# Moving the gated DeltaNet's steps in a hand-ordered schedule, and one reload to the end of it

## The chip, the cores and the metric

The kernel runs on one core of one Trainium2 chip. The metric is the device time of one execution in microseconds (us). Engines are named as in the profile: PE is TensorE's matmuls, PEld its weight loads, DVE is VectorE, ACT is ScalarE, POOL is GpSimd, SP is the queue that loads the weights.

## The reference

Two layers over 256 tokens of width 2048, in float32. Layer 0 is forgetting attention beside a convolution module; layer 1 is a gated DeltaNet; each is followed by a SwiGLU layer. The change touches layer 1 alone:

```
proj = h @ w_in                      # q, k: 16 heads; v, z: 32 heads of 128
qkv = silu(causal_depthwise_conv(qkv, short_conv))
q = l2_normalize(q) * 128 ** -0.5;  k = l2_normalize(k)
o = chunk_gated_delta_rule(q, k, v, g, beta)   # needs the inverse of a unit
                                               # lower triangular matrix per chunk
o = rms_norm(o, o_norm) * silu(z)
h = h + o @ w_out                    # w_out has 4096 rows
```

## The kernel before

**The stream of groups.** The whole network is a stream of groups. One group makes 512 columns of one projection: four chunks of 512 rows of weights, and in each chunk PE runs 16 products with the upper part of the weights (`w_hi`, 512 columns, L1811) and 16 with the rest (`w_lo`, 256 columns, L1804). ACT rounds the raw weights to `w_hi` (L562), DVE subtracts to get `w_lo` (L959), each in two halves per chunk. At the end of a group ACT copies half of each PSUM row block to `tmp` (L569), DVE adds it to the other half (L965), and that frees the block for the next group.

**The sets.** The DeltaNet's heads are worked in four sets of 4 query/key and 8 value heads (set `j`, pairs `a` of heads). Set `j` is woven into the six groups that follow its own projections: sets 0 to 2 into `in1` (z0, z1 of this set, then q, k, v0, v1 of the next; a hardware loop over its later rounds), set 3 into `in1_last` (z0, z1 and four groups of `out1`, whose lower half of the input are sets 0 and 1). The segment `out1b` then takes sets 2 and 3 from `hs[0]`, chunk 0 and 1 from set 2, chunk 2 and 3 from set 3.

**The order.** Each engine has a generator (`gdn_pe`, `gdn_dve`, `gdn_act`, `gdn_pool`) that is advanced by ticks, 24 per group and engine, 144 per set. `yield from upto(clock, n)` puts what follows at tick n+1. So a number in these calls is a place in that engine's in-order queue, six to a chunk; it is no time. The engines then wait for each other by semaphores. DVE and ACT prepare the weights of a chunk ahead, so their ticks come in the queue beside the splits of the next chunk; in the last chunk of a group the ticks lie between the sums (`in_turn`).

**The steps of a set.** (1) POOL waits for the last outputs of the set before, stores them (`og_save`), waits for that, and loads the rows of `L` and `I` (L1635) by broadcast; it masks them (`affine_select`, L1645) and clears `Xb` and `XTb`, which lie where the L2 norm's squares (`qk_sq`) were. (2) DVE multiplies k and then q by their L2 factors (L1447, semaphore `l2_dve`). (3) PE makes the key products (L1953, L1954), ACT the exponentials of `L` (L896), DVE the product (L1455, L1457), PE the score products (`scores`, L2036) and DVE the product with `I` (L1467). (4) When all four pairs of `L` are done, POOL stores its diagonal blocks and loads them as `Lb` (L1662); DVE inverts them (`invert`, from tick 41). (5) PE transposes the values (L1971), DVE multiplies them by beta into `vb` (L1478). (6) The inverse goes back through DRAM into `XT`, DVE transposes it into `X` (L1486); then come the products that join the blocks (Y5, Z5, Y6, Z6; L1981), the solution for the two halves (U0, P, V1) and the output (O, L2022 and on). (7) ACT sums the output's squares (L930) and takes Ln and Exp (L935, L937), DVE scales into `os` (L1517, with one copy of the norm per head), PE transposes (L2030), DVE multiplies by gain and z into `zs` (L1524).

**The reload.** The outputs of sets 0 to 2 lie in DRAM and come back: sets 0 and 1 into `qk_in` for `out1`, set 2 into `og_old`, set 3 stays in `zs`. ACT rounds them (`og_upper`, L602), DVE subtracts (`og_lower`, L1034), PE waits for `og_ready`. `og_old` lies in the space of `Xb` and `XTb` and is loaded behind the inverse of set 3; its two halves are copied in chunks 1 and 2 of the last group of `in1_last`.

Of the kernel before, what the change touches and what calls it, by code (L numbers as in the profile page):

```python
# [13 lines left out]
P = 128  # L14
T = 256
# [135 lines left out]
def trunk(nc, x, norm_mix0, w_in0, fgate_bias0, conv_w0, conv_b0, conv_ln_g0, conv_ln_b0, w_out0,  # L151
# [14 lines left out]
    with ctx:  # L166
# [145 lines left out]
        og_old_in = sem("og_old_in")  # L312
# [110 lines left out]
        def pool_program(pool):  # L423
# [83 lines left out]
            def visit(here, before, kc):  # L507
# [24 lines left out]
                if s.deltanet:  # L532
# [11 lines left out]
                    if b == len(s.groups) - 1:  # L544
                        for _ in steps[0]:
                            pass
            walk(pool, visit)


        def scalar_program(act):  # L550
# [89 lines left out]
            def visit(here, before, kc):  # L640
# [233 lines left out]
        def gdn_act(act, j):  # L874
# [39 lines left out]
            for a in range(SQ):  # L914
                yield from upto(clock, 95 + a)
                y_copy(act, j, a, P_Y5)
            for a in range(SQ):
                yield from upto(clock, 105 + a)
                y_copy(act, j, a, P_Y6)
            for t, tk, need in ((0, 113, P_U0), (1, 121, P_V1)):  # L920
# [5 lines left out]
            for a in range(SQ):  # L926
                yield from upto(clock, 125 + a)
# [5 lines left out]
            yield from upto(clock, 130)  # L933
# [18 lines left out]
        def vector_program(dve):  # L952
# [135 lines left out]
            def visit(here, before, kc):  # L1088
# [10 lines left out]
                if s.name == "out1b" and here.starts:  # L1099
                    og_lower(6, 2, zs)  # L1100
                taps = before is not None and before.b in before.s.conv_of
                for c in range(NCH):
# [15 lines left out]
                    if s.name == "in1_last" and b == 5 and c in (1, 2):  # L1118
                        og_lower(3 + c, 1, og_old)
# [321 lines left out]
        def gdn_dve(dve, j):  # L1441
# [28 lines left out]
            for n in range(N_TICKS):  # L1470
                next(inverse)
                yield from upto(clock, clock[0] + 1)
            assert next(inverse, None) is None
            for a in range(SQ):
                yield from upto(clock, 76 + a)
                dve.wait_ge(gd_pe[a], NP * j + P_VT)
                beta = gate_b[:, :, bass.ds(SV * j + 2 * a, 2)].rearrange("p t b -> p b t")
                nc.vector.tensor_tensor(vb[:, 2 * a:2 * a + 2], aux[a][:].rearrange("p (b t c) -> p b t c", b=2, t=TT),  # L1478
                                        beta.unsqueeze(3).to_broadcast([P, 2, TT, P]), ALU.mult).then_inc(gd_dve[a], 1)
            yield from upto(clock, 85)  # L1480
            dve.wait_ge(xd_in, 64 * j + 64)
            dve.wait_ge(gd_pool, NO * j + O_XZERO)
            for r in range(4):
                yield from upto(clock, 85 + r)
# [3 lines left out]
            for a in range(SQ):  # L1488
                yield from upto(clock, 99 + a)
# [12 lines left out]
            for a in range(SQ):  # L1502
                yield from upto(clock, 109 + a)
# [3 lines left out]
            for a in range(SQ):  # L1507
                yield from upto(clock, 117 + a)
# [4 lines left out]
            for a in range(SQ):  # L1513
                yield from upto(clock, 133 + a)
# [4 lines left out]
            for a in range(SQ):  # L1519
                yield from upto(clock, 137 + a)  # L1520
# [106 lines left out]
        def gdn_pool(pool, j):  # L1627
# [534 lines left out]
```

## Time and profile before

| what | value |
|---|---|
| median of 3 runs | 2876.73 us (2876.12 to 2880.29) |
| the profiled execution's own time | 2876.12 us |
| its span, first to last instruction | 2874.6 us |
| mean granted TensorE clock | 0.983 |
| PE busy | 2761.7 us, 96% |
| DVE, ACT, POOL busy | 66%, 49%, 19% |

The four sets lie between about 1260 and 2023 us of the span. In the timeline a row gives the start of a run of equal instructions, how long it lasted, and in brackets how long the engine stood still before it and what released it. Matmul rows overlap a little, since matmuls are pipelined.

### The profile page before, as it was taken

The numbers are of one execution on the slowest core, as the hardware profiler recorded it, in microseconds if no ns is written. First come the engines' busy times: TensorE is split into PE (matmuls) and PEld (weight loads), VectorE is DVE, ScalarE is ACT, GpSimd is POOL, SyncE is SP. The second block draws the span as 40 slices with busy tenths as digits, with TensorE's granted clock in tenths as the row PEclk, the third lists the DMA queues.
The fourth block names the chain that finished last, engine by engine and source line by source line (L and its number), as shares of the span: only waits on it lengthen the run. The fifth ranks groups of instructions, "written<-read, shape, count | busy, mean of one in ns | idle before, by whom it ended". The sixth has DMA issues, their size and how long they took to land. (4 is left out here: it accounts for less than half of the span.)

```text
span 2874.6 us, 43741 instructions
## 1 busy us (share of the span) xinstructions
PE 2761.7 (96%) x15925; PEld 2420.5 (84%) x15925; DVE 1888.9 (66%) x2476; ACT 1399.3 (49%) x2136; POOL 544.1 (19%) x508
## 2 busy tenths in 40 slices
PE   5999999999999999999999999989999999999997
PEld 5888788888888888887978878879888888888886
DVE  4699675655655557678679577775765555555555
ACT  3477544444444444464473563744454444444443
POOL 4001140211211215111020010120332112101114
PEclk8999999999999999999999999999999999999999
DMA  5454355556555555465355454563455555555553
GB/s 181 156 167 162 110 193 195 185 182 193 188 189 191 190 176 189 148 209 167 121 202 158 155 162 142 188 195 132 171 195 190 186 187 186 190 188 190 190 172 106
DMA packets 245816, 501.20 MB, mean 174 GB/s; under 512 B 10904, under 2 KB 11513, under 8 KB 244121
## 3 DMA queue, kind: packets, MB, share of 16 engines
q1 hardware_dynamic: 237232, 473.99, 50.2%
q0 software_dynamic: 5616, 24.75, 2.5%
q8 instruction: 96, 1.57, 0.2%
q10 hardware_dynamic: 2808, 0.38, 0.1%
q14 instruction: 64, 0.52, 0.1%
HBM read 491.64 MB, written 7.44 MB: 174 GB/s over the span
## 5 line engine op out<-in xcount | busy, mean ns | idle before, releaser
L959 DVE TENSOR_TENSOR w_lo<-raw,w_hi 128x1024 fp32r<-128x1024 f32 (+1 forms) x912 | 1149.8, 1296 | 724.9 <-ACT w_hi L562 723.6
L562 ACT ACTIVATE w_hi<-raw 128x1024 fp32r<-128x1024 f32 (+1 forms) x912 | 907.0, 1037 | 937.4 <-PE acc L1804 921.2
L1811 PE MATMUL acc<-xs,w_hi 128*128 128x512 f32 x5120 | 1293.2, 399 | 56.4 <-ACT w_hi L562 23.2
L1811 PEld LDWEIGHTS acc<-xs,w_hi 128*128 128x128 f32 x5120 | 941.7, 191 | 243.9 <-issue 31.4
L1804 PEld LDWEIGHTS acc<-xs,w_lo 128*128 128x128 f32 x5120 | 666.4, 191 | 36.3 <-DVE w_lo L959 5.8
L1804 PE MATMUL acc<-xs,w_lo 128*128 128x256 f32 x5120 | 689.9, 284 | 4.1 <-DVE w_lo L959 4.1
L1811 PE MATMUL acc<-hs,w_hi 128*128 128x512 f32 x1920 | 466.2, 391 | 3.9 <-ACT w_hi L562 3.9
L1811 PEld LDWEIGHTS acc<-hs,w_hi 128*128 128x128 f32 x1920 | 350.3, 188 | 71.0 <-ACT w_hi L562 4.7
L569 ACT ACTIVATE tmp<-acc 128x256 f32<-128x256 f32 x448 | 169.1, 382 | 281.3 <-PE acc L1804 217.8
L1804 PEld LDWEIGHTS acc<-hs,w_lo 128*128 128x128 f32 x1920 | 251.4, 191 | 12.5
L1804 PE MATMUL acc<-hs,w_lo 128*128 128x256 f32 x1920 | 255.3, 282 | 0.0
L494 POOL TENSOR_TENSOR ut<-gt,ut 128x1024 f32<-128x1024 f32 x22 | 52.9, 2405 | 837.7 <-DVE ut L1026 837.7
L965 DVE TENSOR_TENSOR ut<-acc,tmp 128x256 f32<-128x256 f32 x336 | 134.0, 420 | 104.6 <-ACT tmp L569 101.4
L472 POOL TENSOR_TENSOR xT<-xT,ut 128x256 f32 (+1 forms) x140 | 105.6, 776 | 507.8 <-DVE ut L965 507.8
L1053 DVE SCALAR_TENSOR_TENSOR gt<-ut,short_w,gt 128x255 f32<-128x255 f32 (+2 forms) x192 | 83.5, 498 | 0.2
L483 POOL TENSOR_TENSOR sq_acc<-sq_acc,sq_one 128x256 f32<-128x256 f32 x60 | 69.1, 1152 | 4.7
L502 POOL TENSOR_TENSOR hs<-ut,hs 128x1024 f32 (+1 forms) x22 | 68.3, 3104 | 5.3 <-POOL hs L499 5.3
L481 POOL TENSOR_TENSOR sq_one<-xT 128x256 f32 (+1 forms) x60 | 63.1, 1052 | 8.4 <-POOL sq_acc L483 4.6
L965 DVE TENSOR_TENSOR gt<-acc,tmp 128x256 f32<-128x256 f32 x96 | 38.3, 420 | 33.1 <-ACT tmp L569 31.8
L1026 DVE TENSOR_TENSOR ut<-ut,rstd 128x1024 f32<-128x1024 f32 x48 | 58.5, 1218 | 0.0
L1683 POOL DMA_DIRECT2D og_save<-zs x3 | 2.7, 913 | 259.8 <-DVE zs L1524 259.8
L1334 ACT ACTIVATE prod<-u_pad,conv_w 128x256 f32<-128x256 f32 x120 | 49.8, 497 | 2.1 <-DVE conv L1346 1.2
(288 smaller groups left out, 1641.6 us busy)
## 6 DMA issues: line engine op xcount, KB each, us to landing
raw<-in_w_in SPq DMA_DIRECT2D x136, 1024.0 KB, 5.2
raw<-in_w_gate SPq DMA_DIRECT2D x88, 1024.0 KB, 5.2
raw<-in_w_up SPq DMA_DIRECT2D x88, 1024.0 KB, 5.2
raw<-in_w_down SPq DMA_DIRECT2D x64, 1024.0 KB, 5.1
raw<-in_w_out SPq DMA_DIRECT2D x48, 1024.0 KB, 5.2
raw<-in_w_down SPq DMA_DIRECT2D x32, 768.0 KB, 4.5
L<-g_rows POOLq DMA_DIRECT2D x4, 1536.0 KB, 7.2
I<-g_rows POOLq DMA_DIRECT2D x4, 1536.0 KB, 11.6
```

The source lines that it names most:

```text
L472: nc.gpsimd.tensor_tensor(row, row, ut[:, m], ALU.add).then_inc(resid_added, 1)
L481: nc.gpsimd.tensor_tensor(sq_one[:], row, row, ALU.mult).then_inc(sq_made, 1)
L483: nc.gpsimd.tensor_tensor(sq_acc[:], sq_acc[:], sq_one[:], ALU.add).then_inc(sq_added, 1)
L502: nc.gpsimd.tensor_tensor(hb[:, bass.ds(4 * i, 4), 1, :], ut[:], hi.bitcast(F32), ALU.subtract).then_inc(h_ready, 1)
L562: nc.scalar.activation(w_hi[:, c % 2, k], raw[:, c, k], ACT.Copy).then_inc(hi_ready, 2 if kc == 1 else 1)
L569: nc.scalar.activation(tmp[:, m % 2], acc[:, m, T:2 * T], ACT.Copy).then_inc(tmp_ready, 1)
L959: nc.vector.tensor_tensor(w_lo[:, c % 2, k], raw[:, c, k], w_hi[:, c % 2, k].bitcast(F32), ALU.subtract).then_inc(lo_ready, 2 if kc == 1 e ...
L965: nc.vector.tensor_tensor(dst, acc[:, m, 0:T], tmp[:, m % 2], ALU.add).then_inc(acc_free, 1)
L1026: nc.vector.tensor_tensor(dst, dst, rstd[:].unsqueeze(1).to_broadcast([P, 4, T]), ALU.mult)\
L1053: last = nc.vector.scalar_tensor_tensor(gt[:, m, s:T], ut[:, m, 0:T - s], w, gt[:, m, s:T], ALU.mult, ALU.add)
L1804: last = mm(acc[:, m, T:2 * T], w_lo[:, c % 2, k, cols], r[:, kk, 0], start=False, stop=end, skip_group_check=True)
L1811: mm(acc[:, m, :], w_hi[:, c % 2, k, cols], r[:, kk], start=kk == 0, stop=end, skip_group_check=True)
```

## The change

The places of the steps in the queues move, and `og_old` gets another place in memory.

- The key products wait for both L2 multiplications (`2 * j + 2`); the score products of pair a stand right behind the key products of pair a + 2, three ticks earlier than before.
- POOL masks `I` right behind `L`; the wait for `l2_dve` now stands before the clearing of `Xb` and `XTb`.
- The transposes of the values go from ticks 73 to 76 to 46 to 49, their product with beta from DVE's 76 to 79 to 48 to 51, in between the steps of the inverse.
- Everything behind the inverse moves three ticks forward (DVE's transposes of `X` one, the scaling and the last transposes and outputs four).
- `og_old` lies where `L` and `os` are. Set 3's outputs are stored as well, and `og_old` is loaded behind that store, at the end of `in1_last`. Its copies stand at the start of `out1b`.

```
+        og_old = sb("og_old", [P, SV, T], at=h_at + 40960)
-        og_old = sb("og_old", [P, SV, T], at=xn_at)
...
                     if b == len(s.groups) - 1:
                         for _ in steps[0]:
                             pass
+                        if s.name == "in1_last":
+                            pool.dma_start(og_old[:], og_rows(2)).then_inc(og_back, 16)
...
                     all_heads(act, gd_pe, NP * SETS)
+                    act.wait_ge(og_back, 48)
+                    og_upper(4, 2, og_old)
                     og_upper(6, 2, zs)
...
-                    if s.name == "in1_last" and b == 5 and c in (1, 2):
-                        act.wait_ge(og_old_in, 16)
-                        act.wait_ge(og_ready, 4)
-                        all_heads(act, gd_pe, NP * (SETS - 1) + (P_Z6 if c == 1 else P_O))
-                        og_upper(3 + c, 1, og_old)
...
-            yield from upto(clock, 130)
+            yield from upto(clock, 127)
             all_heads(act, gd_act, NA * (j + 1))
             nc.scalar.activation(o_rs[:], o_ss[:], ACT.Ln, ...
...
                 if s.name == "out1b" and here.starts:
+                    og_lower(4, 2, og_old)
                     og_lower(6, 2, zs)
...
             for n in range(N_TICKS):
                 next(inverse)
+                if 48 <= clock[0] < 52:
+                    a = clock[0] - 48
+                    dve.wait_ge(gd_pe[a], NP * j + P_VT)
+                    ... # the product with beta into vb, as it stood behind the inverse
                 yield from upto(clock, clock[0] + 1)
...
-                yield from upto(clock, 133 + a)
+                yield from upto(clock, 129 + a)
                 dve.wait_ge(gd_pe[a], NP * j + P_O)
                 dve.wait_ge(rms_o, 2 * j + 2)
...
             for t, fill, sign in ((L, -NEG, 1), (I, NEG, -1)):
-                if sign < 0:
-                    pool.wait_ge(l2_dve, 2 * j + 2)
-                    apart(pool)
                 ...
+            pool.wait_ge(l2_dve, 2 * j + 2)
+            apart(pool)
             pool.memset(Xb[:, 0:1024], 0.0).then_inc(gd_pool, 1)
...
-            last = isinstance(j, int) and j == SETS - 1
-            if last:
-                pool.dma_start(og_old[:], og_rows(SETS - 2)).then_inc(og_old_in, 16)
             yield from upto(clock, 144)
             all_heads(pool, gd_dve, ND * (j + 1))
-            if not last:
-                apart(pool)
-                pool.dma_start(og_rows(j), zs[:]).then_inc(og_saved, 16)
-                pool.wait_ge(og_saved, 16 * j + 16)
+            apart(pool)
+            pool.dma_start(og_rows(j), zs[:]).then_inc(og_saved, 16)
+            pool.wait_ge(og_saved, 16 * j + 16)
...
                 yield from upto(clock, 18 + 2 * a)
-                pe.wait_ge(l2_dve, 2 * j + 1)
+                pe.wait_ge(l2_dve, 2 * j + 2)
                 ... # key products
+                if a >= 2:
+                    scores(pe, mm, j, a - 2)
-            for a in range(SQ):
-                yield from upto(clock, 25 + 2 * a)
-                pe.wait_ge(l2_dve, 2 * j + 2)
+            for a in range(2, SQ):
+                yield from upto(clock, 22 + 2 * a)
                 scores(pe, mm, j, a)
...
-                yield from upto(clock, 73 + a)
+                yield from upto(clock, 46 + a)
                 pe.wait_ge(gd_act[a], NA * j + A_LT)
...
-                yield from upto(clock, 135 + a)
+                yield from upto(clock, 131 + a)
                 pe.wait_ge(gd_dve[a], ND * j + D_OS)
```

## Rows read from the trace of the kernel before

**Rows 1.** The page: its span, and part 1 of it.

```profile
span 2874.6 us, 43741 instructions
...
PE 2761.7 (96%) x15925; PEld 2420.5 (84%) x15925; DVE 1888.9 (66%) x2476; ACT 1399.3 (49%) x2136; POOL 544.1 (19%) x508
```

**Rows 2.** The waits of PE: total us, times, longest.

```profile
PE acc L1811 <- DVE ut L965: 21.3, 22, 4.5
```

**Rows 3.** Timeline of PE, set 0, first key products and behind the third.

```profile
1282.69 0.49 PE L1953 MATMUL aux<-qk_in 128*128 128x128 f32 x2 [1.22 <-DVE qk_in L1447]
...
1288.29 1.30 PE L1804 MATMUL acc<-xs,w_lo 128*128 128x256 f32 x8
```

**Rows 4.** Timeline of DVE in set 0, then of PE in set 1.

```profile
1283.34 1.22 DVE L1447 TENSOR_TENSOR qk_in<-qk_in,qk_sq 128x1024 f32<-128x1024 f32 x1
...
1290.96 0.47 DVE L1457 SCALAR_TENSOR_TENSOR L<-aux,gate_b,L 128x256 f32<-128x256 f32 x1
...
1478.02 1.91 PE L1811 MATMUL acc<-xs,w_hi 128*128 128x512 f32 x4 [3.65 <-ACT w_hi L562]
```

**Rows 5.** Timeline of ACT, set 0 and set 1.

```profile
1290.79 0.63 ACT L569 ACTIVATE tmp<-acc 128x256 f32<-128x256 f32 x2
...
1469.75 0.40 ACT L896 ACTIVATE L<-L,gate_c 128x128 f32<-128x128 f32 x1 [4.56 <-POOL L L1645]
```

**Rows 6.** Timelines of DVE and PE, set 0, start of the inverse.

```profile
1317.48 0.17 DVE L1545 TENSOR_TENSOR prod<-XTb,Lb 128x4 f32<-128x4 f32 x1 [7.42 <-DMA Lb<-l_diag]
...
1320.19 1.19 PE L1811 MATMUL acc<-xs,w_hi 128*128 128x512 f32 x4 [3.44 <-DVE ut L965]
```

**Rows 7.** Timelines of DVE and PE, values (set 1) and inverse (set 0).

```profile
1544.07 0.68 DVE L1478 TENSOR_TENSOR vb<-aux,gate_b 128x512 f32<-128x512 f32 x1
...
1538.30 0.60 PE L1971 MATMUL aux<-ident,vs 128*128 128x128 f32 x4
...
1370.77 0.71 DVE L1486 STREAM_TRANSPOSE X<-XT 32x512 f32<-32x512 f32 x1
...
1371.62 1.01 PE L1981 MATMUL aux<-XT,L 128*128 128x64 f32 x8
```

**Rows 8.** Timelines of ACT and DVE, set 0, the output norm.

```profile
1429.35 1.28 ACT L935 ACT_TABLE_LOAD   x1
...
1432.45 2.01 ACT L562 ACTIVATE w_hi<-raw 128x1024 fp32r<-128x1024 f32 x2
...
1434.68 0.68 DVE L1517 TENSOR_TENSOR os<-aux,o_rs 128x512 f32<-128x512 f32 x1
...
1437.02 0.87 DVE L1053 SCALAR_TENSOR_TENSOR gt<-ut,short_w,gt 128x253 f32<-128x253 f32 x2
```

**Rows 9.** Timelines at the end of set 3 and 2; landing times of `qk_in`.

```profile
2022.37 0.74 DVE L1524 SCALAR_TENSOR_TENSOR zs<-aux,vec,zs 128x512 f32<-128x512 f32 x1
...
2022.55 3.82 PE L1811 MATMUL acc<-hs,w_hi 128*128 128x512 f32 x16
...
2028.12 3.82 PE L1811 MATMUL acc<-hs,w_hi 128*128 128x512 f32 x16
...
1829.24 0.91 POOL L1683 DMA_DIRECT2D og_save<-zs  x1 [85.90 <-DVE zs L1524]
...
1837.43 0.56 POOL L1635 DMA_DIRECT2D L<-g_rows  x1 [7.28 <-DMA og_save<-zs]
...
DMA to landing us min/median/max: 6.3/7.9/9.5
...
2010.71 1.04 ACT L602 ACTIVATE hs<-og_old 128x1024 fp32r<-128x1024 f32 x1
...
2012.76 1.22 DVE L1034 TENSOR_TENSOR hs<-og_old,hs 128x1024 fp32r<-128x1024 f32 x1
```

**Rows 10.** PE after its longest wait in set 3; busy time and clock there.

```profile
1897.10 5.95 PE L1811 MATMUL acc<-xs,w_hi 128*128 128x512 f32 x16 [8.59 <-DVE xs L1034]
...
1897.00:1903.00 6.00, 5.90 (x17) 4.70 (x18) 6.00 (x7) 0.23 (x1) 0.90 (x1) 0.63 0.51 149
```

More of the change, by code:

```diff
@@ L914, in gdn_act @@
             for a in range(SQ):
-                yield from upto(clock, 95 + a)
+                yield from upto(clock, 92 + a)
                 y_copy(act, j, a, P_Y5)
             for a in range(SQ):
-                yield from upto(clock, 105 + a)
+                yield from upto(clock, 102 + a)
                 y_copy(act, j, a, P_Y6)
-            for t, tk, need in ((0, 113, P_U0), (1, 121, P_V1)):
+            for t, tk, need in ((0, 110, P_U0), (1, 118, P_V1)):
                 for a in range(SQ):
@@ L926, in gdn_act @@
             for a in range(SQ):
-                yield from upto(clock, 125 + a)
+                yield from upto(clock, 122 + a)
                 act.wait_ge(gd_pe[a], NP * j + P_O)
@@ L1117, in visit @@
                         og_lower(2, 2, qk_old)
-                    if s.name == "in1_last" and b == 5 and c in (1, 2):
-                        og_lower(3 + c, 1, og_old)
                     if c == 0 and before is not None:
@@ L1471, in gdn_dve @@
                 next(inverse)
+                if 48 <= clock[0] < 52:
+                    a = clock[0] - 48
+                    dve.wait_ge(gd_pe[a], NP * j + P_VT)
+                    beta = gate_b[:, :, bass.ds(SV * j + 2 * a, 2)].rearrange("p t b -> p b t")
+                    nc.vector.tensor_tensor(vb[:, 2 * a:2 * a + 2], aux[a][:].rearrange("p (b t c) -> p b t c", b=2, t=TT),
+                                            beta.unsqueeze(3).to_broadcast([P, 2, TT, P]), ALU.mult).then_inc(gd_dve[a], 1)
                 yield from upto(clock, clock[0] + 1)
             assert next(inverse, None) is None
-            for a in range(SQ):
[L1475 to L1480, printed above, removed]
+            yield from upto(clock, 84)
             dve.wait_ge(xd_in, 64 * j + 64)
@@ L1483, in gdn_dve @@
             for r in range(4):
-                yield from upto(clock, 85 + r)
+                yield from upto(clock, 84 + r)
                 part = slice(32 * r, 32 * r + 32)
@@ L1488, in gdn_dve @@
             for a in range(SQ):
-                yield from upto(clock, 99 + a)
+                yield from upto(clock, 96 + a)
                 dve.wait_ge(gd_pe[a], NP * j + P_Z5)
@@ L1502, in gdn_dve @@
             for a in range(SQ):
-                yield from upto(clock, 109 + a)
+                yield from upto(clock, 106 + a)
                 dve.wait_ge(gd_pe[a], NP * j + P_Z6)
@@ L1507, in gdn_dve @@
             for a in range(SQ):
-                yield from upto(clock, 117 + a)
+                yield from upto(clock, 114 + a)
                 dve.wait_ge(gd_pe[a], NP * j + P_P)
@@ L1519, in gdn_dve @@
             for a in range(SQ):
-                yield from upto(clock, 137 + a)
+                yield from upto(clock, 133 + a)
                 dve.wait_ge(gd_pe[a], NP * j + P_OT)
@@ L1973, in gdn_pe @@
             for a in range(SQ):
-                yield from upto(clock, 93 + a)
+                yield from upto(clock, 90 + a)
                 pe.wait_ge(inv_dve, N_INV * j + N_INV)
@@ L1983, in gdn_pe @@
             for a in range(SQ):
-                yield from upto(clock, 97 + a)
+                yield from upto(clock, 94 + a)
                 pe.wait_ge(gd_act[a], NA * j + A_Y5)
@@ L1987, in gdn_pe @@
             for a in range(SQ):
-                yield from upto(clock, 103 + a)
+                yield from upto(clock, 100 + a)
                 pe.wait_ge(gd_dve[a], ND * j + D_X5)
@@ L1995, in gdn_pe @@
             for a in range(SQ):
-                yield from upto(clock, 107 + a)
+                yield from upto(clock, 104 + a)
                 pe.wait_ge(gd_act[a], NA * j + A_Y6)
@@ L1999, in gdn_pe @@
             for a in range(SQ):
-                yield from upto(clock, 111 + a)
+                yield from upto(clock, 108 + a)
                 pe.wait_ge(gd_dve[a], ND * j + D_X6)
@@ L2005, in gdn_pe @@
             for a in range(SQ):
-                yield from upto(clock, 115 + a)
+                yield from upto(clock, 112 + a)
                 pe.wait_ge(gd_act[a], NA * j + A_V0)
@@ L2011, in gdn_pe @@
             for a in range(SQ):
-                yield from upto(clock, 119 + a)
+                yield from upto(clock, 116 + a)
                 pe.wait_ge(gd_dve[a], ND * j + D_R1)
@@ L2017, in gdn_pe @@
             for a in range(SQ):
-                yield from upto(clock, 123 + a)
+                yield from upto(clock, 120 + a)
                 pe.wait_ge(gd_act[a], NA * j + A_V1)
```

2 lines of the change are left out of this document (removed).

## The prediction

> **What bounds the kernel now.** I read the first part of the page, then TensorE's waits, then the timeline of each engine through the four sets. TensorE (PE) is busy for 96% of the span [rows 1], so a change pays only where PE stands still. Its waits put most of what is left in the middle of the kernel on the sums: 21.3 us in 22 pieces, of 4.5 us at most [rows 2]. There PE waits for PSUM rows that VectorE has not yet added up.
>
> The timelines show five places in a set. (1) PE reaches the key Gram products 1.2 us before the first L2 multiplication is done [rows 3]. (2) In sets 1 and 3 ScalarE stands 4.56 us in front of the first exponential of `L`, because the rows of `L` come late; its `w_hi` copy is then late and PE stands 3.65 us [rows 4, 5]. Sets 0 and 2 lack this. (3) VectorE stands before the inverse until `Lb` has landed, 7.42 us in set 0, and PE then waits 3.44 us for a sum [rows 6]. (4) The inverse keeps VectorE busy without a gap, with further waits of PE at its end. (5) The gated outputs end the set; the store, and behind it the next set's `L` load, hang on them.
>
> **The change, part by part.** The arithmetic is the same. Operations move in four in-order queues, so the question is at each wait who comes later.
>
> *Key products wait for both L2 multiplications; scores come three ticks earlier.* In set 0 the second multiplication starts at 1283.34 and ends at 1284.56, while PE started at 1282.69 [rows 3, 4]: 1.9 us more of standing. PE then reaches the score product of head pair 0 (tick 23, behind the third key product) at 1288.29 + 1.9 = 1290.2; what it needs, the first product of `L`, starts its last instruction at 1290.96 for 0.47 us [rows 3, 4]. ScalarE sets that time and it hardly moves, so PE stands 1.5 us more: 3.4 in all. Not all of it counts, since PE stands later anyway for `Lb`. What counts is how far the last `L` product slides. It hangs on the next two `tmp` copies, at 1290.79 now, some 1.4 us after their matmuls were done [rows 5]; 3.4 - 1.4 = 2.0 us. So **+2.0** in sets 0 and 2 (bounds: 0 if ScalarE hides it, 3.4 + 1.9 if all stands and the clock falls too). Sets 1 and 3 get their `L` rows earlier, because the set before ends earlier relative to PE; the 4.56 us go and the 2.0 come: **-2.5** each (bounds -5.5 and +2). Together **-0.9**. The earlier select of `I` on GpSimd and the later clearing of `Xb` and `XTb`
>
> A rule speaks against the first of these. The Trainium skill (SBUF — State Buffer, the section on who interferes with whom) has a GpSimd operation that reads SBUF and a VectorE operation with two SBUF inputs exclude each other. By it the select of `I`, now ahead of the multiplications, could hold back the second one where `L` is late; by the rows' sum `L` is no longer late, so it would change nothing here.
>
> *Values transposed at ticks 46 to 49, multiplied by beta at 48 to 51.* VectorE gets four multiplications of 0.68 us, 0.60 apart [rows 7], 2.4 us, inside the stretch that it runs without a gap and where PE waits for it: +2.4. PE loses four groups of transposes of 0.6 us from the part behind [rows 7], of which I count 1.4, since they overlap their neighbours. **+1.0 per set** (bounds 0 and 2.4).
>
> *Everything behind the inverse three ticks earlier.* The transposes of `X` end at 1370.77 + 0.71 = 1371.48, PE's first product on them starts at 1371.62 [rows 7]. There is 0.1 us of slack. PE goes three ticks forward here, VectorE one. Three ticks of PE are half a chunk, up to 2.8 us; against that VectorE is free of the 2.4 us above. I take 0.6 of new stall. Likewise for the V1 products, which now meet VectorE between the sums of a group's last chunk: 0.4. **+1.0 per set** (bounds 0 and 2.8).
>
> *The output norm.* ScalarE's Ln and Exp with a table load each take 3.1 us, from 1429.35 to the `w_hi` copies at 1432.45 [rows 8]. At tick 131 they stand behind both halves of chunk 2's `w_hi`; at tick 128 they stand between the halves. A chunk of PE takes 5.57 us [rows 9]. Counted from the end of chunk 0, when the buffer is free: first half 1.2, norm 3.1, second half 1.0 = 5.3, just in time. But VectorE then has its half of `w_lo` (1.2), a step of the short convolution (0.87) and the multiplication by the norm (0.68) [rows 8] before PE's output transposes: 8.05 against 5.57, 2.5 us. The other three heads cost about 0.7 more. **+3.2** in sets 0 to 2 (bounds 0, and 5.1 with a fallen clock). In the last set there are no convolutions and PE stands at this place already: +0.3.
>
> *`og_old` shares its place with `os`.* Before, it is loaded in the middle of the last set, and its copies are hidden. Now the load is the last of a serial chain: last gated output, store of set 3, its completion, load of set 2, ScalarE's copy, VectorE's subtraction, PE's first product of `out1b`. GpSimd holds the residual additions behind it, which nothing urgent needs while PE stands. Prices: 0.9 from the output to the store; issue at 1829.24 to the next DMA at 1837.43, 8.2 us; landing 6.3 to 9.5, median 7.9; 1.04 + 1.22 on the two engines and 0.3 of hand-over [rows 9]. Together 19.6. Now VectorE's last output ends at 2023.1 and PE passes into `out1b` at 2022.55 [rows 9]. It comes four ticks earlier, two thirds of a chunk or 3.7 us, and, by my estimate, another 2.4 because the outputs no longer lie between the sums: 3.7 + 2.4 - 0.6 = 5.5 us ahead of PE's end. 19.6 - 5.5 = **14.1 us**; bounds 12.5 and 15.7 by the landing, 10 and 18 with the estimate at twice and at nothing. Next is the clock: after 8.59 us of standing still the granted clock was 0.63 (between the levels of 1.2 and 2.4 GHz) and 16 products took 5.95 us instead of 3.82 [rows 10, 9]: **+2.1**. With 0.3 for the last norm: +16.5.
>
> The Trainium skill (DMA: Bandwidth & Descriptors, Bandwidth) gives 6.15 us for 1 MB loaded from HBM alone. It bears on this, as the weight queue is full and stands still with PE; by it for both transfers the chain would be some 3.8 us shorter, an estimate from that page, and the change still slower.
>
> **Sum.** -0.9 + 4 x 1.0 + 4 x 1.0 + 3 x 3.2 + 16.5 = +33.2. The profiled execution took 2876.12 us (span 2874.6 [rows 1]), 0.6 below the median, so 2909.3 from it and 2909.9 from the median; I say 2909.5.
>
> **Rivals.**
> - *Only the tail costs.* The producers keep up in their half chunks, and the norm is hidden: the terms inside the sets are between -5 and +5, the tail stays. 2876.7 + 15.5 +- 6 gives 2886 to 2898. For it: ScalarE and VectorE have idle time in sets 0 to 2 there. Against it: the sum above finds only 0.1 and 0.3 us of slack.
> - *The stalls add, the clock falls at each.* Every new stall of 2 us or more brings up to 1.9 us of slow products, as after the 3.65 us wait, where 4 products took 1.91 us [rows 4]. Six more of them and the longer landing: 2915 to 2928.
> - *Faster.* The earlier end of a set takes away both late loads and their slow products (-5.5 twice), the earlier `L` shortens the wait for `Lb` in all sets, 3.4 us each, and the tail is hidden. It decides at one point: the last gated output must come 19.6 us before PE enters `out1b`, where I find 5.5. Then 2876.7 - 11 - 3 = about 2862. Against it: the output needs the last set's chunk 2 of its last group, which is within 11 us of the end.
> - *No change*: gains within the sets cancel a tail of 12; they would have to reach every bound at once.
>
> **Chances.** Forecast 0.45 (2898 to 2915), only the tail 0.27, more stalls 0.13, faster 0.08, no change 0.03, slower by a little between no change and the tail 0.04. About 0.2% (5.8 us) can be told from no change. Faster 0.08, same 0.04, slower 0.88. The range 2884 to 2922 leaves out the faster and the unchanged case and the upper end, not quite 2 in 10.
>
> **What would show it.** The tail: a wait of PE of 11 to 16 us ahead of the first `out1b` product, released through the `hs` subtraction, with the `og_old` issue some 8 us behind a fourth store. Key products: waits of 3 us instead of 1.2 per set, and score products waiting 1 to 2 us. ScalarE's wait of 4.56 us gone in sets 1 and 3. PE waiting 2 to 3 us before the output transposes (L2030's) in sets 0 to 2. The waits for the sums of the group with the inverse grown by a microsecond or two. I am wrong if the tail's wait is under 8 us, if `Lb` lands earlier relative to PE in all sets, or if PE meets the norm without waiting.

## The result and the profile after

| what | before | after |
|---|---|---|
| median, 4 runs each on the same chip | 2878.51 us (2876.12 to 2883.76) | 2925.95 us (2924.06 to 2928.42) |
| ratio after / before | | 1.0164 (95% interval 1.0149 to 1.0179), +47 us (43 to 52) |
| span of the profiled execution | 2874.6 us | 2923.3 us |
| mean granted TensorE clock | 0.983 | 0.974 |

The change makes the kernel 1.6% slower: +47 us where +33 was forecast, and above the range's upper end of 2922. The page's first lines answer to [rows 1]:

```profile
span 2923.3 us, 43721 instructions
PE 2781.6 (95%) x15925; PEld 2435.1 (83%) x15925; DVE 1894.0 (65%) x2476; ACT 1401.8 (48%) x2136; POOL 545.3 (19%) x509
```

PE does the same products and is busy 19.9 us longer; the rest of the 48.7 us is standing still. Where, the view of busy time by stage says, one row per set (from the set's first L2 sums to the next set's) and one for the start of `out1b`. Columns: stretch, its length, then busy time of each engine with its instructions, the granted clock, DMA. First the kernel before:

```profile
1265.00:1450.00 185.00, 177.12 (x1074) 154.94 (x1073) 142.37 (x240) 101.12 (x187) 17.58 (x24) 0.98 0.45 144
1450.00:1643.00 193.00, 178.01 (x1073) 154.88 (x1072) 145.36 (x240) 101.44 (x188) 23.36 (x29) 0.98 0.50 165
1643.00:1832.00 189.00, 179.50 (x1073) 155.83 (x1074) 144.14 (x240) 101.85 (x188) 22.58 (x29) 0.97 0.48 158
1832.00:2023.00 191.00, 173.83 (x1051) 152.38 (x1050) 130.31 (x192) 99.71 (x187) 33.88 (x43) 0.96 0.52 172
```

The same for the changed kernel:

```profile
1267.00:1461.00 194.00, 180.68 (x1071) 157.02 (x1070) 143.50 (x240) 101.69 (x187) 16.32 (x25) 0.96 0.44 141
1461.00:1666.00 205.00, 181.89 (x1075) 158.23 (x1074) 145.79 (x240) 102.00 (x188) 25.05 (x30) 0.95 0.48 158
1666.00:1867.00 201.00, 184.32 (x1072) 159.68 (x1073) 147.48 (x240) 102.80 (x189) 22.52 (x29) 0.94 0.45 147
1867.00:2058.00 191.00, 175.78 (x1051) 153.61 (x1049) 127.91 (x191) 98.35 (x185) 33.28 (x42) 0.96 0.49 168
2058.00:2080.00 22.00, 11.88 (x48) 9.91 (x49) 9.71 (x10) 8.10 (x9) 3.40 (x6) 0.69 0.41 143
```

The four sets went from 758 to 791 us. Length less busy time grew by 5.4, 8.1 and 7.2 us in sets 0 to 2 and fell by 2.0 in set 3: +18.8. The busy time for practically the same number of products grew by 3.6, 3.9, 4.8 and 2.0: +14.2. In sets 0 to 2 that second part (12.3 us) goes with a lower granted clock, 0.96 to 0.94 in place of 0.98 to 0.97; in set 3, with 0.96 in both, it is 2.0 us. The tail adds 10.25 of waiting and 2.8 of slow products. Together 46.1; another 1.9 us of busy time fell ahead of the first set, in work that the change does not touch.

PE's waits in the changed kernel, in the form of [rows 2] (total, times, longest), those from the sets and the tail:

```profile
PE acc L1803 <- ACT w_hi L563: 26.1, 8, 16.0
PE aux L1945 <- DVE qk_in L1444: 14.7, 4, 4.3
...
PE acc L1803 <- issue: 10.2, 1, 10.2
PE acc L1796 <- DVE w_lo L957: 10.1, 8, 1.9
PE aux L1974 <- DVE X L1483: 9.9, 3, 4.6
PE aux L2023 <- DVE os L1514: 8.7, 4, 2.4
PE acc L1803 <- DVE ut L963: 8.3, 7, 1.5
PE aux L2029 <- DVE L L1454: 7.3, 8, 1.5
```

The same view of the kernel before, beside [rows 2]:

```profile
PE acc L1811 <- DVE xs L1034: 9.0, 2, 8.6
...
PE aux L1953 <- DVE qk_in L1447: 4.8, 4, 1.2
...
PE acc L1804 <- DVE w_lo L959: 4.1, 4, 1.7
```

Five waits are new or grown: ahead of the key products (L1945, by 9.9 us), of the first products on `X` (L1974, 9.9, none before), of the score products (L2029, 7.3, none before), of the output transposes (L2023, by 7.1 from 1.6) and of the products with `w_lo` (L1796, by 6.0). Two shrank: the wait for the sums, 21.3 us in [rows 2], is 8.3, and the 9.0 us for `xs` (8.59 of it in [rows 10]) are gone. With some smaller ones the balance is the 18.8 us of more standing still in the four sets. ScalarE's waits for the rows of `L` (4.56 us in [rows 5], 4.45 in set 3) are gone, and so are PE's behind them (3.65 us in [rows 4], 3.46 in set 3). In set 3 waits of 3.80 and 2.22 for `w_hi` came in place of the 8.59, which is why that set stands still for less time.

The key products in set 0 wait 3.14 us, 1.22 in [rows 3]. The chunk behind them is slow: the 4 products at 1287.57 took 2.27 us, where 16 take 3.82 [rows 9], about 1 for 4.

```profile
1286.47 0.80 PE L1945 MATMUL aux<-qk_in 128*128 128x128 f32 x2 [3.14 <-DVE qk_in L1444]
...
1287.57 2.27 PE L1803 MATMUL acc<-xs,w_hi 128*128 128x512 f32 x4
```

In sets 1 and 3 the key products wait 1.1 us longer than in sets 0 and 2: 4.30 and 4.13 us against 3.14 and 3.08. There GpSimd masks `L` and `I` just ahead of the multiplications, and VectorE's steps beside it take longer. Set 1, GpSimd and VectorE; then the same place in the kernel with the front alone (only_front, below), where the select of `I` falls on the second multiplication itself:

```profile
1475.23 3.12 POOL L1639 TENSOR_SCALAR_AFFINE_SELECT I<-I 128x1024 f32<-128x1024 f32 x2
1477.32 1.70 DVE L1051 SCALAR_TENSOR_TENSOR gt<-ut,short_w,gt 128x253 f32<-128x253 f32 x2
...
1475.24 3.29 POOL L1642 TENSOR_SCALAR_AFFINE_SELECT I<-I 128x1024 f32<-128x1024 f32 x2
1475.48 2.10 DVE L1447 TENSOR_TENSOR qk_in<-qk_in,qk_sq 128x1024 f32<-128x1024 f32 x1
```

In set 0, with no select beside them, the two convolution steps take 0.87 us and the multiplication 1.22. In set 1 the second multiplication starts 19.7 us behind the set's first L2 sums, in set 0 18.5. The Trainium skill (SBUF — State Buffer, who interferes with whom) has it that a VectorE instruction with two SBUF inputs contends with a GpSimd instruction that reads SBUF, the rule that the prediction weighed. These rows agree with it.

The wait for `X`, set 1, in the order GpSimd, VectorE, PE:

```profile
1553.89 1.57 POOL L1663 DMA_DIRECT2D x_diag<-XTb  x3 [44.81 <-DVE XTb L1619]
1559.12 2.61 POOL L1670 DMA_DIRECT2D XT<-x_diag  x4 [1.82 <-DMA x_diag<-XTb]
1567.10 0.70 DVE L1483 STREAM_TRANSPOSE X<-XT 32x512 f32<-32x512 f32 x1 [3.44 <-DMA XT<-x_diag]
1573.40 1.97 PE L1974 MATMUL aux<-XT,L 128*128 128x64 f32 x8 [4.64 <-DVE X L1483]
1576.98 1.80 PE L1974 MATMUL aux<-XT,L 128*128 128x64 f32 x8
1579.82 1.00 PE L1974 MATMUL aux<-XT,L 128*128 128x64 f32 x8
```

From the issue of `x_diag` to the first transpose the inverse is 13.2 us on its way through DRAM. PE waits 4.64 us, and eight products then take 1.97 and 1.80 us before they take 1.00 again.

The tail, in the order of the chain (last gated outputs, store, load, ScalarE, VectorE, PE; [rows 9] has the prices of before):

```profile
2049.29 2.06 DVE L1521 SCALAR_TENSOR_TENSOR zs<-aux,vec,zs 128x512 f32<-128x512 f32 x3
2052.08 0.93 POOL L1675 DMA_DIRECT2D og_save<-zs  x1 [23.96 <-DVE zs L1521]
2057.51 0.89 POOL L547 DMA_DIRECT2D og_old<-og_save  x1 [4.49 <-DMA og_save<-zs]
2065.71 2.00 ACT L603 ACTIVATE hs<-og_old 128x1024 fp32r<-128x1024 f32 x2 [7.41 <-DMA og_old<-og_save]
2066.79 2.36 DVE L1032 TENSOR_TENSOR hs<-og_old,hs 128x1024 fp32r<-128x1024 f32 x2 [8.04 <-ACT hs L603]
2068.12 6.66 PE L1803 MATMUL acc<-hs,w_hi 128*128 128x512 f32 x16 [10.25 <-issue]
```

The last output ends at 2051.35, PE's last product of `in1_last` at 2057.87, the first of `out1b` starts at 2068.12: a chain of 16.8 us, 6.5 of it beside PE. The 16 products behind it took 6.66 us instead of 3.82. The profile names no releaser for this wait (`issue`); that it hangs on the subtraction into `hs`, as the prediction has it, is read from the order of the rows.

### The profile page after: what moved, and what is told of

The parts are those of the page before. It is cut to its first block and busy times, and to the rows that moved or that the text cites. A ratio compares the mean times of both kernels' runs of the same rounds, so it can differ in the third digit from the quotient of the medians.

```text
span 2923.3 us, 43721 instructions
## 1 busy us (share of the span) xinstructions
PE 2781.6 (95%) x15925; PEld 2435.1 (83%) x15925; DVE 1894.0 (65%) x2476; ACT 1401.8 (48%) x2136; POOL 545.3 (19%) x509
## 5 line engine op out<-in xcount | busy, mean ns | idle before, releaser
L1803 PE MATMUL acc<-xs,w_hi 128*128 128x512 f32 x5120 | 1298.6, 401 | 33.2 <-ACT w_hi L563 22.2
L1796 PEld LDWEIGHTS acc<-xs,w_lo 128*128 128x128 f32 x5120 | 670.1, 192 | 44.7 <-DVE w_lo L957 13.5
L1796 PE MATMUL acc<-xs,w_lo 128*128 128x256 f32 x5120 | 690.9, 285 | 10.1 <-DVE w_lo L957 10.1
L1803 PE MATMUL acc<-hs,w_hi 128*128 128x512 f32 x1920 | 469.1, 393 | 14.1 <-issue 10.2
L1803 PEld LDWEIGHTS acc<-hs,w_hi 128*128 128x128 f32 x1920 | 352.3, 190 | 82.1 <-issue 10.6
L1796 PEld LDWEIGHTS acc<-hs,w_lo 128*128 128x128 f32 x1920 | 251.4, 191 | 12.6
L1796 PE MATMUL acc<-hs,w_lo 128*128 128x256 f32 x1920 | 255.3, 282 | 0.0
L963 DVE TENSOR_TENSOR gt<-acc,tmp 128x256 f32<-128x256 f32 x96 | 38.3, 420 | 33.1 <-ACT tmp L570 31.8
```

The lines of the kernel that those rows point to most:

```text
L963: nc.vector.tensor_tensor(dst, acc[:, m, 0:T], tmp[:, m % 2], ALU.add).then_inc(acc_free, 1)
L1796: last = mm(acc[:, m, T:2 * T], w_lo[:, c % 2, k, cols], r[:, kk, 0], start=False, stop=end, skip_group_check=True)
L1803: mm(acc[:, m, :], w_hi[:, c % 2, k, cols], r[:, kk], start=kk == 0, stop=end, skip_group_check=True)
```

## The experiments

Fourteen kernels were run, on four chips, each beside the kernel before on the same chip (one of the fourteen is the changed kernel itself). "Only" kernels are the kernel before with one part of the change. Differences in us are worked out from the ratio and its interval.

**Without the tail, and the tail alone.** `no_tail` is the changed kernel with `og_old` back at its old place and time; `only_tail` has this alone:

```
+        og_old = sb("og_old", [P, SV, T], at=h_at + 40960)
...
+                        if s.name == "in1_last":
+                            pool.dma_start(og_old[:], og_rows(2)).then_inc(og_back, 16)
```

> The changed kernel with the old reload: og_old lies at its old place, is loaded behind the inverse of set 3 and copied in the last group of in1_last. Theory A (the tail costs what its wait shows): the 10.25 us wait and 2.8 us of slow products ahead of out1b go, so 13 us less than the changed kernel, about 2913. Rival (the tail is most of the loss): 30 us or more less, about 2890, if the waits within the sets are only absorbed elsewhere.

> The kernel before with only the new place of og_old, its load behind the store of set 3 and its copies in out1b. In the kernel before the last gated output ends 0.6 us after PE enters out1b; from that output to the first product the changed kernel took 16.8 us. Theory A: a wait of about 17 us and 3 of slow clock, less the 1.5 us of waits that the copies cause in the last group: +18 to +20. Rival: +13 as in the changed kernel, if the chain does not hang on the last output.

| kernel | median | ratio | difference |
|---|---|---|---|
| no_tail | 2914.09 | 1.0109 (1.0076 to 1.0141) | +31 (22 to 41) |
| only_tail | 2894.55 | 1.0052 (1.0034 to 1.0071) | +15 (10 to 20) |

PE's wait ahead of `out1b` in only_tail:

```profile
PE acc L1804 <- issue: 16.5, 1, 16.5
```

The tail is worth 15 us alone (10 to 20) and 47 - 31 = 16 within the change, with some 10 us of uncertainty. no_tail came out as its Theory A had it (2913 or so). In only_tail the wait, 16.5 us, is near that theory's 17, but its +18 to +20 is at the upper end of the interval, and the rival's +13 lies in it too. The old place of the output leaves a longer wait, 16.5 us; the earlier output of the whole change shortens it to 10.25, at the price of what that output costs. Some 31 us of the loss lie inside the sets.

**The front.** `only_front` has the masking of `I` behind `L`, both L2 waits and the earlier scores (they need no wait of their own there); `front_key1` has the old wait ahead of the key products and the second one ahead of the scores:

```
             for a in range(SQ):
                 yield from upto(clock, 18 + 2 * a)
                 pe.wait_ge(l2_dve, 2 * j + 1)         # only_front: 2 * j + 2
                 ...
+                if a >= 2:
+                    pe.wait_ge(l2_dve, 2 * j + 2)
+                    scores(pe, mm, j, a - 2)
```

> The kernel before with only the front of the sets: key products wait for both L2 multiplications, scores three ticks earlier, select of I ahead of the wait. Theory A (the new waits lie under the wait for Lb, which shrank by what they grew): between -4 and +4 us. Rival (they add up as PE's waits show, 1.9 to 3.1 and 1.4 to 2.3 a set): +16 or more.

> The kernel before with the front changed but for its wait: GpSimd masks I right behind L, the score products stand three ticks earlier, the key products wait for the first L2 multiplication as before. Theory A (the +2.6 us of the whole front came from the longer wait for the second multiplication, and the earlier scores give a little): -4 to 0 against the kernel before. Theory B (the earlier scores themselves cost, because TensorE meets them before L is ready): +1 to +4, with 5 us or more of waits ahead of the score products. No effect either way stays within 1.5 us.

Measured: only_front 2882.85 us, ratio 1.0012 (1.0000 to 1.0024), +3.5 us (0 to 6.9). front_key1 2881.64 us, 1.0003 (0.9994 to 1.0012), +0.9 (-1.7 to 3.5). The first is in the range of Theory A, whose middle is no effect. The second is no effect by its time. PE's waits in only_front, and then two in front_key1:

```profile
PE aux L1952 <- DVE qk_in L1447: 18.8, 4, 5.7
...
PE aux L2037 <- DVE L L1457: 22.0, 6, 7.4
PE acc L1810 <- DVE ut L965: 12.6, 16, 1.1
```

In only_front the key products wait 14 us longer than before and the scores 6.8, and nearly all of it comes back: the waits for the sums fall by 8.8 us, for `xs` by 7.9, for `w_hi` by 2.1. In front_key1 the sums wait 12.6 us instead of 21.3, `xs` 1.1 instead of 9.0, and the score products 22.0 instead of nothing: gains and a loss, with both theories' rows true at once. Key products and scores together wait 25.6 us in only_front and 27.3 in front_key1, so the key wait mostly changes its place.

**The values.** `only_values` has the transposes at 46 to 49 and the multiplication inside the inverse:

```
-                yield from upto(clock, 73 + a)
+                yield from upto(clock, 46 + a)
```

> The kernel before with only the transposes of the values and their product with beta moved into the inverse. Theory A (VectorE is the bound of that stretch): +1 a set, +4 in all, between 0 and +8. Rival (VectorE now arrives at the wait for XT before it has landed, since the 2.4 us of multiplications that stood in front of it are gone): +4 a set or more, with a wait of DVE for XT in the trace.

Measured: 2883.55 us, 1.0013 (1.0001 to 1.0025), +3.7 us (0.3 to 7.2), as Theory A had it. The rival's wait for `XT` is there, but small (1.8 us in two sets). What grows on PE is the wait for `w_lo`, from 4.1 to 10.6 us: the splits stand behind the multiplications in VectorE's queue.

**Everything behind the inverse.** `only_back` has all of it; `back_no_norm` keeps the norm, the scaling and the outputs at their old ticks; `x_part` moves only the first steps:

```
-                yield from upto(clock, 93 + a)        # products on X; 97 to 94 too
+                yield from upto(clock, 90 + a)
...                                                    # ACT 95 to 92, DVE 85 to 84, 99 to 96
```

> The kernel before with only the steps behind the inverse moved (three ticks, the last ones four; the values' product stays in front of them at ticks 76 to 79). Theory A (back is what costs): waits of PE for X and for the output transposes as in the changed kernel, 2.3 us at the norm in sets 0 to 2 and less at X, since the multiplications still cover the landing of XT: +7 to +15. Rival (X's wait comes from the tick alone): +20 or more, with 4 us waits at X.

> As only_back, but the norm's Ln and Exp, the scaling, the last transposes and the outputs stay at their old ticks (130, 133, 135, 137). Theory A: PE's wait ahead of the output transposes goes in sets 0 to 2, 7 to 10 us faster than only_back. Rival (the norm's wait only replaces another one at the next set): no difference beyond 2 us.

> The kernel before with the first steps behind the inverse alone three ticks earlier: the products on X (L1981), ScalarE's Y5 copies, the products after them and VectorE's Z5 copies; the transposes of X one tick. What follows (second products of this kind, U0, V1, output) stays where it was. Theory A (the 12.6 us of moving all steps come from the wait for X and the slow products behind it): +5 to +10, with 5 us of TensorE's waits for X. Theory B (they come mostly from the later steps, which now stand between the sums and splits of the group behind them): 0 to +4, though the waits for X are there.

| kernel | median | ratio | difference |
|---|---|---|---|
| only_back | 2900.75 | 1.0075 (1.0056 to 1.0095) | +22 (16 to 27) |
| back_no_norm | 2892.11 | 1.0042 (1.0029 to 1.0055) | +12 (8 to 16) |
| x_part | 2888.22 | 1.0021 (1.0011 to 1.0031) | +6 (3 to 9) |

Two of PE's waits in only_back:

```profile
PE aux L2030 <- DVE os L1517: 9.8, 4, 2.7
PE aux L1981 <- DVE X L1486: 5.4, 3, 1.8
```

The norm, with the scaling, last transposes and outputs, is 2900.75 - 2892.11 = 8.6 us, as Theory A had it, with some 7 us of uncertainty. The other steps cost 12, by the medians of the two runs about half with the products on `X` and half with those behind them. Both theories of only_back missed on something: the total is the rival's, but the rival explained it by waits for `X` of 4 us, and they are 1.8 at most. In x_part the waits for `X` are 5.5 us and the time +6, as its Theory A had it. The later steps add about 6 more (1 to 11), which no single wait of PE in back_no_norm accounts for. Two things stand in the profiles. VectorE waits for PE's products at its copies into `XT`, in back_no_norm and in every other kernel that has these steps moved:

```profile
DVE XT L1506 <- PE aux L2044: 11.7, 12, 2.4
```

It is 3.7 us before and 1.9 in x_part. And PE's busy time, for the same products, is 12.0 us above that of the kernel before in back_no_norm and 10.5 in x_part, while its standing still grew by 3.5 and 1.5 us only. Part of that may be the execution: on these chips the kernel before itself took between 2872.8 and 2887.5 us, at granted clocks of 0.983 to 0.979. Neither is shown to be the cause; that part stays open.

**Do the parts add?** `front_values` has front and values together, `values_back` values and back_no_norm.

> The kernel before with the front and the values' move together. Theory A (additive): the sum of the two alone. Rival (the front's shorter wait for Lb gives VectorE the room for the 2.4 us): less than the sum by 3 us or more.

> The kernel before with two parts: the values inside the inverse, and the steps behind the inverse up to the output three ticks earlier. The norm, the front and the reload are as before. Alone these two parts cost 3.6 and 12.6 us. Theory A (the values' multiplications used to lie between the end of the inverse and the transposes of X and covered the way of X through DRAM; both parts together lay that way bare): VectorE waits 2 us or more for XT and TensorE 3 to 5 us ahead of L1974's products in at least two sets, and the kernel is 22 to 30 us over the one before. Theory B (the parts add): +16, 2893 to 2898, and TensorE's wait for X stays under 2 us in each set.

Measured: front_values 2889.50 us, 1.0036 (1.0023 to 1.0049), +10 us (7 to 14), where the sum of the two is 7: Theory A, and not the rival's saving. values_back 2896.07 us, 1.0043 (1.0027 to 1.0059), +12 us (8 to 17), where the sum is 16. In values_back:

```profile
PE aux L1981 <- DVE X L1486: 5.9, 3, 3.7
DVE X L1486 <- DMA XT<-x_diag: 2.5, 1, 2.5
```

My Theory A here was that the values' multiplications, once gone from behind the inverse, lay the way through DRAM bare. It fell: one set shows a VectorE wait of 2.5 us where two or more were expected, and the time is no larger than the sum. Theory B's sum was right; its waits for `X` were not all under 2 us, one is 3.7. All four parts alone give 3.5 + 3.7 + 21.6 + 15.0 = 43.8 us, the whole 47 (43 to 52). Within the intervals, which leave some 9 us for the sum of the four, the parts add.

**The key wait, undone in the whole change.** `after_key1` is the changed kernel with

```
-                pe.wait_ge(l2_dve, 2 * j + 2)
+                pe.wait_ge(l2_dve, 2 * j + 1)
```

and the second wait ahead of the scores; `after_again` is the changed kernel itself, measured once more.

> The changed kernel with one thing undone: the key products wait for the first L2 multiplication again (the score products, still three ticks earlier, for the second). Theory A (each new wait on TensorE costs its own length, the slow products behind it, and what it pushes into the inverse): the four waits ahead of the key products go back from 14.7 us to 4.8, the scores then wait a little longer for L; the kernel comes 3 to 9 us under the changed one (about 2917 to 2923 where the changed one has 2926). Theory B (TensorE waits later anyway, for L or for Lb, so the key wait only moves): within 3 us of the changed kernel.

> The changed kernel once more, word for word, beside the kernel before on this chip, to place the run with the key wait undone. Theory A (the key wait costs its waits and little more, 3 to 7 us): the ratio comes out at 1.0125 to 1.0150, lower than the 1.0164 first measured. Theory B (the key wait costs 10 us or more in the whole change, because it also pushes the inverse and the wait for X): 1.0150 to 1.0180 again. TensorE's waits are those of the first profile: 15 us ahead of the key products, 10 ahead of L1974's, 9 ahead of L2023's, 10 at the tail.

Measured: after_key1 2914.80 us, 1.0112 (1.0098 to 1.0127). after_again 2925.78 us, 1.0152 (1.0132 to 1.0171). The medians differ by 11 us, the ratios by 0.0040 (and by 0.0052 from the first measurement), 12 and 15 us, each with 6 to 7 us of uncertainty. PE's waits in after_key1:

```profile
PE aux L2030 <- DVE L L1454: 12.3, 7, 2.9
...
PE acc L1803 <- DVE ut L963: 10.2, 11, 1.5
...
PE aux L1945 <- DVE qk_in L1444: 8.3, 4, 3.1
PE aux L1975 <- DVE X L1483: 8.0, 4, 4.0
```

The waits for key products, scores, `X` and sums went from 14.7 + 7.3 + 9.9 + 8.3 = 40.2 to 38.8: a wait of one kind turned into others, and this view gives only a small part of the 11 us. Against the profiles of after and after_again PE stands still 2.3 and 3.2 us less and is busy 4.7 and 8.6 us less, with a granted clock of 0.978 in this profile and 0.974 and 0.973 in those two. Both theories of after_key1 missed: the time gained is by its middle above the 3 to 9 us of Theory A, and the key waits went back to 8.3 us only, where it had 4.8. after_again's ratio lies in Theory B's range, just above the end of Theory A's (1.0150); its interval reaches into both. That the wait costs more within the change (11) than by itself (3.5 - 0.9 = 2.6) is likely, at these intervals not certain.

**The rows of L earlier.** GpSimd no longer waits for the store between storing and loading:

```
                 pool.dma_start(og_rows(j), zs[:]).then_inc(og_saved, 16)
-                pool.wait_ge(og_saved, 16 * j + 16)
...
             pool.wait_ge(rows_in, 32 * j + 32)
+            if not (isinstance(j, int) and j == 0):
+                pool.wait_ge(og_saved, 16 * j)
```

> The kernel before with one wait moved: GpSimd issues the loads of L and I right behind the store of the outputs and waits for that store only behind these loads, instead of ahead of them. Theory A (the rows of L come some 6 us earlier in sets 1 to 3; ScalarE's 4.56 us in sets 1 and 3 go, and with them TensorE's 3.65 us and its slow products): -5 to -11 us. Theory B (the time comes back as a longer wait for the sums of the group with the inverse, where VectorE is the one that is late): -3 to +1. Theory C (store and loads running together land no earlier): no effect, with the rows landing less than 3 us earlier.

> The moved wait and, with it, the front of the change with its old key wait (I masked right behind L, scores three ticks earlier). Alone the front did nothing (+0.9 us) and TensorE stood 22 us ahead of the score products, 7.4 at most in a set with late rows. Theory A (only the late rows kept it from paying: the last product with L comes earlier, and with it Lb and the inverse): 2 us or more under the kernel with the moved wait alone. Theory B (the scores stand too early for L in every set): level with it or above it, with 10 us or more of TensorE's waits ahead of the scores.

Measured: rows_early 2876.38 us, 0.9985 (0.9974 to 0.9996), -4.3 us (-7.5 to -1.2). rows_key1 2875.77 us, 0.9987 (0.9977 to 0.9996), -3.7 us. Set 1 in rows_early, GpSimd and then ScalarE:

```profile
1449.01 0.92 POOL L1685 DMA_DIRECT2D og_save<-zs  x1 [87.48 <-DVE zs L1524]
1450.04 0.57 POOL L1635 DMA_DIRECT2D L<-g_rows  x1
...
1466.37 3.32 POOL L1647 TENSOR_SCALAR_AFFINE_SELECT L<-L 128x1024 f32<-128x1024 f32 x2 [13.33 <-DMA I<-g_rows]
...
1469.83 0.40 ACT L896 ACTIVATE L<-L,gate_c 128x128 f32<-128x128 f32 x1 [2.64 <-POOL L L1647]
```

The load is issued 1.0 us behind the store instead of 7.2. From the store to the first select it is 17.4 us, 19.9 before (1447.01 to 1466.91): only 2.5 us of the 6.2 arrive. ScalarE still waits 2.64 instead of 4.56, and PE's waits of 3.65 and 3.46 us for `w_hi` in the sets are gone. But the select of `L` now falls on the two convolution steps ahead of the first multiplication, which take 2.54 us instead of 0.87, and PE's waits for the key products go from 4.8 to 7.8 us. So Theory C was right on the landing and wrong on its price, and the time fell just short of Theory A's -5. The two kernels are level, as rows_key1's Theory B had it, so late rows were not the only reason why the scores gave nothing; PE still waits 11.4 us ahead of them. These two are the only ones here that beat the kernel before, by 0.15% and 0.13%.

## Why the prediction was right on the sign and low on the size

By its own steps:

The parts are those of the runs of one part each; the last row is the whole change.

| step | forecast | measured |
|---|---|---|
| key products and scores | -0.9 | +3.5 (0 to 6.9) |
| values | +4.0 | +3.7 (0.3 to 7.2) |
| everything behind the inverse | +4.0 | +12.1 (8.4 to 15.8) |
| output norm, sets and tail | +9.9 | +8.6 (2 to 15) |
| tail | +16.2 | +15.0 (9.8 to 20.4) |
| sum; whole change | +33.2 | +47.2 (42.9 to 51.5) |

*The step that failed is "everything behind the inverse three ticks earlier".* It was put at +1.0 per set, with "up to 2.8 us" of earliness set against VectorE being "free of the 2.4 us", 0.6 for the products on `X` and 0.4 behind. Alone it measured 12.1 us, 3.0 per set (2.1 to 4.0), three times the term and about its upper bound of 2.8. Half of it is the products on `X` (x_part), 6.1 us with 5.5 us of waits, where the term had 4 x 0.6 = 2.4. The credit of 2.4 us doesn't hold in the whole change either: with the multiplications gone, VectorE stood free 3.44 us in set 1 (9.9 us in all), waiting for `XT` on its way through DRAM, and the inverse, with the multiplications in it, took longer: in set 1 it started 1.9 us earlier behind the set's first L2 sums, took 38.3 us instead of 35.2 and ended 1.2 us later. PE's waits for `X` came to 9.9 us. The other half, with the steps that follow, had 4 x 0.4 = 1.6 in the forecast and measured about 6; it shows as no one wait of PE, and its cause stays open.

*The front's sign was wrong.* Its gain was to be ScalarE's wait of 4.56 us and PE's of 3.65 in sets 1 and 3. They did go. But the key products wait 3.1 to 4.3 us per set (1.22 + 1.9 = 3.1 was the forecast), the scores 1.4 to 2.3. In sets 1 and 3, where the gain was to be, the masking of `L` and `I` takes 1.1 us of it back by holding VectorE's steps, which the prediction put at nothing: `L` was indeed earlier, and just for that the selects came beside the steps ahead of the multiplications. The term of 2.0 let part of PE's standing be hidden by a later wait for `Lb`. VectorE's waits for `Lb` are down from 28.2 us to 5.4 in the changed kernel, so that cover is used up; but they are down to 4.9 in only_front too, where the whole front costs 3.5 us. So why undoing the key wait took 11 us off the changed kernel isn't settled by them.

*A sign of being wrong came true.* The prediction said that it was wrong if `Lb` landed earlier relative to PE in all sets. The inverse, which VectorE starts when `Lb` is there, starts 0.2, 1.9, 1.8 and 3.4 us earlier behind the set's first L2 sums than before, in sets 0 to 3. The rival "faster" had put 3.4 us a set on that; the time went the other way, as what PE gained at the sums and at `xs` it lost ahead of key products, scores, `X`, norm and `w_lo`.

*The clock was counted at one place only.* The sum had 2.1 us for slow products, at the tail. The stages show 14.2 us more of busy time in the four sets, 43% of what they lost. The forecast's 16.7 us for the sets is near the 18.8 us of standing still that the profile shows, but in part by luck: waits grew by some 42 us and others shrank by some 23, among them the 9.0 us for `xs`, which no term had. The time is that balance plus the slow products. This is nearest to the rival "the stalls add, the clock falls at each", with a chance of 0.13 and 2915 to 2928. Slow products do follow the new waits (2.27 us for 4 behind the key wait, 1.97 for 8 behind the one for `X`, where 1.28 and 1.00 are usual); the longer landing that this rival also had did not come.

*The tail's wait was put too high, and its price came out near by luck.* The chain took 16.8 us instead of 19.6, since the store came back after 5.4 us instead of 8.2; the output came 6.5 us ahead of PE's end instead of 5.5. Both make the wait shorter: 10.25 us where 14.1 was forecast and the prediction looked for 11 to 16; the slow products cost 2.8 instead of 2.1. By the profile that is 13.1 us for a forecast of 16.2. The 15.0 of only_tail is near 16.2 for another reason: there the output comes 0.4 us behind PE's end instead of 6.5 ahead, and the wait is 16.5 us. In that kernel the store came back after 6.8 us and the load after 6.2, in the changed one after 5.4 and 8.2. The Trainium skill (DMA: Bandwidth & Descriptors, Bandwidth) has 6.15 us for a load of 1 MB, as the DMA engines' busy time alone; the prediction's estimate from it was a chain 3.8 us shorter than forecast. It was 2.8 shorter: here the load, from its issue to ScalarE's first copy, took 2 us more than the page's figure.

*The values and the norm were right in size.* The norm's waits in the changed kernel are 2.3 to 2.4 us in sets 0 to 2 (2.5 forecast) and 1.6 in the last. The values cost 0.9 us a set (0.1 to 1.8) instead of 1.0, seen on PE as the wait for `w_lo`.

*One sign was wrong.* The waits for the sums were to grow by a microsecond or two. They fell by 13 us. The front alone does that (12.6 us in front_key1), the values alone in part (14.8), the steps behind the inverse don't (24.2 in only_back): with the front PE stands earlier in each set, ahead of key products and scores, and VectorE is less behind at the sums.

## What to carry to other kernels

An instruction placed between a transfer's issue and its consumer is cover for the consumer's engine: VectorE waited 9.9 us for `XT` in the changed kernel and not at all in the kernel before. Whether that costs time is another question, and values_back, no slower than the sum of its parts, says that it need not. When PE is over 95% busy and a schedule adds waits of 2 to 4 us, count each wait and then the slow products behind it; in the four sets here they were 18.8 and 14.2 us. Where a wait is expected to be swallowed by a later one, check that the change leaves that later wait in place. And before an operation of GpSimd is moved, look at which steps of VectorE it will then stand beside.

## What the runs showed that was not expected

- The way of the inverse through DRAM (end of the inverse to the first transpose of `X`) took 10.2 to 13.8 us in the changed kernel: 13.8 in set 1 and 10.2 in set 3, both with VectorE waiting for it. It took at most 10.3 in set 1 of after_key1, where VectorE did not wait. Why isn't settled.
- VectorE's wait for `Lb` fell from 28.2 us in four sets to 4.5 in front_key1, while the kernel's time did not change: what PE gained at the sums it lost ahead of the scores.
- Issuing a load 6.2 us sooner, right behind a store, brought its data 2.5 us sooner.
- The multiplication by the L2 factors took 2.10 us instead of 1.22, and two convolution steps 2.54 instead of 0.87, where a select of GpSimd ran beside them.
